# Building the first attention head inside the in-projection, and storing keys ahead of values

## The chip, the cores and the metric

The kernel runs on one core of a Trainium2 chip. The metric is the device time of one launch, in microseconds (us). The engines named below are TensorE (PE), VectorE (DVE), ScalarE (ACT), GpSimd (POOL) and SyncE (SP), which here only issues DMA.

## The reference

Two post-norm encoder layers work on a prompt of 1024 rows and a sample of 32 rows, 1024 columns wide. Cut to what matters here:

```python
u = layer_norm(x) * (1 + sc1) + sh1                       # sc1, sh1, g1, sc2, ... = silu(c) @ w_ada + b_ada
aq, ak, av, bq, bk, bv, cq, ck, cv, cf = split(u @ w_in)  # heads of 64: 6 of A (2 key heads), 5 of B, 5 of C
# A: window of own chunk and 2 before it, sink, relative bias; B: own chunk and 8 before it, bias; C: forget gates cf
o  = concat(group_rms(attn_a), group_rms(attn_b), group_rms(attn_c)) * g_out
x  = layer_norm(ALPHA * x + g1 * (o @ w_out)) * ln1_g + ln1_b
f  = square(relu((layer_norm(x) * (1 + sc2) + sh2) @ w1)) @ w2
x  = layer_norm(ALPHA * x + g2 * f) * ln2_g + ln2_b
# also returned: the newest key and value rows of every group, and the log forget values
```

## The kernel before

All products are made in three passes, high times high, low times high and high times low, where the high part is a float32 rounded for PE and the low part is the rest. Each layer is a row of stages, each a block with one program per engine; a stage opens for all engines when every engine has ended the one before. The order inside a stage is written out by hand, engine by engine, with semaphores between the engines. In the text, layer 0 is the first and layer 1 the second.

**The in-projection stage.** The weights come as 10 chunks (1 MB each) into two raw slots `w_raw0` and `w_raw1` of `WB` bytes; ACT makes the high part (`high_part`), POOL the low part (`low_parts`, L1058), which also counts the slot free in `raw_free`. Chunks 0 to 2 give the keys (6 tiles of `qk_t`), chunks 3 to 5 the values, chunks 6 to 9 the queries (8 tiles). The values are made in 27 steps j, nine row tiles t for each of three chunks (L1117); between them PE turns the keys back into rows, tile t = j // 3 in two halves (`turn_k`, L1095). DVE copies each value tile to `v_rows` (L1245) and each half of turned keys to the one buffer `k_stage` (L1253), which it may fill again only when the stores of the tile before it have landed (`b_kout`). PE may turn a half only when DVE has copied the same half of the tile before, and it starts the first query product when all value tiles are copied. DVE reads the query products with L1209, here called query reads 0 to 7.

In the same stage some conditioning columns are made: for tiles in `w_ada_v`, which has one buffer, SP loads the tile (`sp_conditions`, L283) once DVE has done with the last one, and DVE multiplies and sums it in two instructions (L292); tiles 8 and 9 are done after the turned keys t = 6 and t = 7. Others go through `w_ada_b`, loaded by ACT, multiplied on POOL (L1072) and summed on ACT.

SP's queue at the end of the values is: conditioning tile 8, key store 5, conditioning tile 9, weight chunk 7, then for each t the value store and, after every third one, a key store (6, 7, 8), then chunks 8 and 9 and, when the gate rows are made (L1302), two small stores (L1049). SP issues in order, so a wait holds all that is behind it.

**The attention stage.** There are 16 heads of 8 query tiles. Per tile PE makes scores (L1447), DVE adds the bias and finds the row maximum (`logits`, L1571), ACT takes the exponent, PE turns the result, ACT and DVE split it into two parts, PE multiplies by the values. Scores need the head's keys in parts (`keys_hi`, `keys_lo`) and queries in parts (`queries`); POOL makes them (L1409, L1411) and masks two corners of the bias that SP has loaded. For the first head the stage begins with ACT's table load (L235), ACT's high keys (L1499), DVE's low keys (L1543), while POOL makes queries, masks and the two value parts (L1423, L1425). Then DVE makes three constants: `minus_sink` (L1545), `ident_r` (L1547) and `causal_r` (L1548). PE waits for all of that, the two rounded constants included (`d_rounded`), though only the C heads use these in their scores.

Of the kernel before, what the change touches and what calls it, by code (L numbers as in the profile page):

```python
# [23 lines left out]
P = 128  # L24
# [42 lines left out]
def build(nc, io):  # L67
# [28 lines left out]
    with ExitStack() as ctx:  # L96
# [96 lines left out]
        ks_hi = [at(f"keys_hi{s}", D0 + 4096 * s, [P, SEQ], F32R) for s in range(2)]  # L193
        ks_lo = [at(f"keys_lo{s}", D0 + 8192 + 4096 * s, [P, SEQ], F32R) for s in range(2)]
# [3 lines left out]
        q_st = [at(f"queries{s}", W0 + 4096 * s, [P, SEQ], F32R) for s in range(2)]  # L198
        bias_h = [at(f"bias{s}", W0 + 8192 + 4096 * s, [P, SEQ]) for s in range(2)]
# [365 lines left out]
        GROUPS = ((0, 384), (384, 320), (704, 320))  # L565

# [357 lines left out]
        for l in range(DEPTH):  # L924
# [60 lines left out]

            with nc.Block() as block:
                @block.sync
                def _(sp):
# [51 lines left out]
                    sp_conditions(sp, "B", l, 9, 10)  # L1040
                    sp_weights(sp, l, 7, 1)
                    for t in range(NTT):
                        sp.wait_ge(b_ev, V_EV - NTT + t + 1)
                        store("v", t, v_tok[:, t, :], b_vout)
                        if t % 3 == 2:
                            store_k(6 + t // 3)
                    sp_weights(sp, l, 8, 2)
                    sp.wait_ge(b_rows, 3)
# [4 lines left out]
                def _(pool):  # L1053
# [24 lines left out]
                    for n in range(2, IN_CH):  # L1078
                        low_parts(n)
                        if n < 8:  # L1080
                            products(done, done + (4, 4, 3, 4, 4, 1)[n - 2])
                            done += (4, 4, 3, 4, 4, 1)[n - 2]

# [57 lines left out]
                def _(act):  # L1141
# [46 lines left out]
                    high_part(9)  # L1188

                @block.vector  # L1190
                def _(dve):
# [107 lines left out]
                    query(6)  # L1299
                    query(7)  # L1300
# [14 lines left out]
            span = {"a": 2, "b": 5, "c": NPT}  # L1315
# [12 lines left out]
            with nc.Block() as block:  # L1328
                @block.sync
                def _(sp):  # L1330
                    def bias(hn):
                        g, h = heads[hn][0:2]
                        if hn >= 2:
                            sp.wait_ge(d_lg, NPT * (hn - 1))
                        if g == "a":
                            dst, src = bias_h[hn % 2][:, 0:2 * P], bass.AP(scr_a.tensor, h * P * EXT_A + 127,
                                                                           [[EXT_A - 1, P], [1, 2 * P]])
                        elif g == "b":
                            dst, src = bias_h[hn % 2][:, 0:5 * P], bass.AP(scr_b.tensor, (l * BH + h) * (P * EXT_B) + 127,
                                                                           [[EXT_B - 1, P], [1, 5 * P]])  # L1340
                        else:
                            if h == 0:
                                sp.wait_ge(b_fout, 32)
                            dst, src = bias_h[hn % 2][:].rearrange("p (i t) -> p i t", t=P), \
                                bass.AP(scr_f.tensor, h * P, [[0, P], [CH * P, NPT], [1, P]])
                        sp.dma_start(dst, src).then_inc(d_bias[hn % 2], 16)

                    sp.wait_ge(b_bias, 16 * (BH + (AH if l == 0 else 0)))
                    bias(0)
# [26 lines left out]
                def _(pool):  # L1376
# [13 lines left out]
                    for hn, (g, h, qt, half, kt, vc, oc) in enumerate(heads):  # L1390
# [16 lines left out]
                        q = qk[a:a + 64, qt, 0:SEQ]  # L1407
                        hi = q_st[s][a:a + 64, :]
                        own.did(pool.tensor_copy(hi, q))  # L1409
                        own.settle()  # L1410
                        own.did(pool.tensor_tensor(q_st[s][64 - a:128 - a, :], q, hi.bitcast(F32), ALU.subtract), d_qb)  # L1411
                        if g != "c":
                            w = span[g] * P
                            pool.wait_ge(d_bias[s], 16 * (hn // 2 + 1))
                            own.did(pool.memset(bias_h[s][0:64, w - 64:w], -MASKED), d_mask)
                            own.did(pool.memset(bias_h[s][64:P, 0:64], -MASKED), d_mask)
                        if first_of[m] == hn:
# [4 lines left out]
                            own.settle()  # L1422
# [10 lines left out]
                def _(pe):  # L1433
                    def scores(n):
# [48 lines left out]
                    pe.wait_ge(d_rounded, 2)  # L1483
# [10 lines left out]
                def _(act):  # L1494
                    load_tables(act)
                    first = heads[0]
                    a0 = 64 * first[3]
# [39 lines left out]
                def _(dve):  # L1537
                    own = Own(dve, dve_step)
                    first = heads[0]
                    a0 = 64 * first[3]  # L1540
# [760 lines left out]
```

## Time and profile before

| | |
|---|---|
| median of three runs | 3206.3 us (3202.11 to 3210.19) |
| the profiled execution | 3209.08 us |
| its span, first to last instruction | 3207.3 us |
| PE busy | 2925.9 us, 91% |
| DVE, ACT, POOL busy | 1589.9, 874.6, 1514.6 us |
| mean granted TensorE clock | 0.935 |

A busy PE is not always a PE at its peak: its matmuls are pipelined, and its clock has two levels, 1.2 and 2.4 GHz, which the profile gives as a granted clock of 0.5 and 1. Times in the rows below are counted from the first instruction of the span. A row of a timeline gives the start, the duration, engine, line and operation, and in brackets how long the engine was idle before it and whose end it waited for.

### The profile page before, as it was taken

What the parts mean: (1) busy time and instruction counts of PE and PEld (TensorE: products, weight loads), DVE (VectorE), ACT (ScalarE), POOL (GpSimd) and SP (SyncE); (2) the same over time, 40 slices, a digit from 0 to 9 for tenths busy, and PEclk for the clock granted to TensorE, in tenths of its full rate; (3) what the DMA queues carried; (4) which work ended last, traced back from release to release, by engine and by line L of the source; (5) the groups of instructions that cost most, each with busy time, mean ns of one, the idle gap of its engine ahead of it and who ended that gap; (6) DMA issues with size and microseconds to landing.
All of it is one profiled execution on the core that took longest, in us unless ns stands there. A gap on an engine that the chain in (4) does not pass through costs nothing. (4 is left out here: it accounts for less than half of the span.)

```text
span 3207.3 us, 46999 instructions
## 1 busy us (share of the span) xinstructions
PE 2925.9 (91%) x18646; PEld 2794.3 (87%) x18646; DVE 1589.9 (50%) x3213; ACT 874.6 (27%) x1710; POOL 1514.6 (47%) x680
## 2 busy tenths in 40 slices
PE   5999899787899999999979998987979999999993
PEld 5999789565899999999979897985759999999993
DVE  6552677457433333333675418765654333333347
ACT  1331476325200110011253317653341010011001
POOL 2693596125334343434339818942434343434334
PEclk6999899889899999999769999997989999999996
DMA  5451211422111111110534402113211111111112
GB/s 227 163 171 54 76 45 44 141 85 77 59 47 44 47 39 52 39 52 26 201 146 148 170 16 88 50 49 143 101 61 53 40 50 41 50 42 41 51 43 92
DMA packets 117351, 253.63 MB, mean 79 GB/s; under 512 B 42564, under 2 KB 78952, under 8 KB 103700
## 3 DMA queue, kind: packets, MB, share of 16 engines
q1 hardware_dynamic: 110868, 228.58, 20.8%
q10 hardware_dynamic: 6336, 23.07, 2.0%
q8 instruction: 94, 1.54, 0.2%
q14 instruction: 53, 0.43, 0.0%
HBM read 217.19 MB, written 42.19 MB: 81 GB/s over the span
## 5 line engine op out<-in xcount | busy, mean ns | idle before, releaser
L378 PE MATMUL psum<-u_hi,w_hi 128*128 128x352 f32 x2016 | 650.7, 323 | 3.6 <-DVE v_rows L1245 3.6
L378 PE MATMUL psum<-u_lo,w_hi 128*128 128x352 f32 x2016 | 651.8, 323 | 0.0
L378 PE MATMUL psum<-u_hi,w_lo 128*128 128x352 f32 x2016 | 650.9, 323 | 0.0
L2168 DVE SCALAR_TENSOR_TENSOR acc_t<-psum,mods,acc_t 128x704 f32<-128x704 f32 x720 | 376.0, 577 | 275.2 <-PE psum L378 275.2
L378 PE MATMUL psum<-h_hi,w_lo 128*128 128x352 f32 x1536 | 495.3, 322 | 0.0
L378 PE MATMUL psum<-h_lo,w_hi 128*128 128x352 f32 x1536 | 495.0, 322 | 0.0
L378 PE MATMUL psum<-h_hi,w_hi 128*128 128x352 f32 x1536 | 494.3, 322 | 0.0
L357 POOL CAST w_hi<-w_raw 128x2048 fp32r<-128x2048 f32 x72 | 136.3, 1893 | 656.5 <-DVEq L2161 357.4
L2151 DVE TENSOR_TENSOR h_relu<-h_relu 128x1056 f32<-128x1056 f32 x64 | 112.2, 1753 | 634.3 <-ACT h_relu L2141 634.3
L378 PEld LDWEIGHTS psum<-u_hi,w_hi 128*128 128x128 f32 x2016 | 379.4, 188 | 4.9 <-issue 4.6
L378 PEld LDWEIGHTS psum<-u_lo,w_hi 128*128 128x128 f32 x2016 | 379.6, 188 | 0.0
L378 PEld LDWEIGHTS psum<-u_hi,w_lo 128*128 128x128 f32 x2016 | 379.0, 188 | 0.0
L2141 ACT ACTIVATE h_relu<-psum 128x1056 f32<-128x1056 f32 x64 | 67.4, 1052 | 1102.4 <-PE psum L378 1094.8
L359 POOL TENSOR_TENSOR w_lo<-w_raw,w_hi 128x2048 fp32r<-128x2048 f32 x72 | 358.9, 4984 | 5.8
L1072 POOL TENSOR_TENSOR ada_products<-w_ada_b,c_rows 128x1024 f32<-128x1024 f32 x88 | 238.6, 2745 | 130.0 <-DVE u_lo L499 96.9
L2088 POOL TENSOR_TENSOR h_lo<-h_relu,h_hi 128x1056 fp32r<-128x1056 f32 x64 | 158.2, 2472 | 283.1 <-ACT h_hi L2143 273.5
L378 PEld LDWEIGHTS psum<-h_hi,w_hi 128*128 128x128 f32 x1536 | 289.4, 188 | 0.0
L378 PEld LDWEIGHTS psum<-h_lo,w_hi 128*128 128x128 f32 x1536 | 289.1, 188 | 0.0
L378 PEld LDWEIGHTS psum<-h_hi,w_lo 128*128 128x128 f32 x1536 | 288.5, 188 | 0.0
L1479 PE MATMUL psum<-v_parts,probs_hi 128*128 128x128 f32 x840 | 198.3, 271 | 8.2 <-DVE o_head L1589 5.8
L1479 PE MATMUL psum<-v_parts,probs_lo 128*128 128x128 f32 x840 | 202.9, 277 | 0.0
L1579 DVE TENSOR_TENSOR probs_lo<-psum,probs_hi 128x512 fp32r<-128x512 f32 (+1 forms) x336 | 157.3, 488 | 89.2 <-ACT probs_hi L1526 84.2
(269 smaller groups left out, 5571.4 us busy)
## 6 DMA issues: line engine op xcount, KB each, us to landing
w_raw<-in_w_all SPq DMA_DIRECT2D x86, 1024.0 KB, 4.8
w_ada_b<-in_w_ada_t ACTq DMA_DIRECT2D x44, 512.0 KB, 3.5
w_ada_v<-in_w_ada_t SPq DMA_DIRECT2D x20, 512.0 KB, 3.3
row_tiles<-in_x_prompt SPq DMA_DIRECT2D x16, 512.0 KB, 12.7
scr_o<-o_head SPq DMA_DIRECT2D x32, 256.0 KB, 2.6
row_tiles<-scr_o SPq DMA_DIRECT2D x16, 512.0 KB, 16.0
x_between_norms<-row_tiles SPq DMA_DIRECT2D x16, 512.0 KB, 2.6
mlp_rows<-x_between_norms SPq DMA_DIRECT2D x16, 512.0 KB, 7.2
```

The lines of the kernel that those rows point to most:

```text
L357: pool.tensor_copy(hi[:, 0:c], raw[s][:, 0:c]).then_inc(pool_step, 1)
L359: pool.tensor_tensor(lo[:, 0:c], raw[s][:, 0:c], hi[:, 0:c].bitcast(F32), ALU.subtract).then_inc(pool_step, 1)
L378: mm = pe.matmul(out[:, b, :], w[s][:, c:c + P], a[:, k, b * NB:(b + 1) * NB], start=(k == 0 and w is w_hi and a is a_hi), stop=(k == n - ...
L1072: pool.tensor_tensor(ada_prod[c][:], ada_b[i % 2][:], c_rows[:, c, :], ALU.mult).then_inc(b_prod, 1)
L1479: mm = pe.matmul(psum[:, 6 + n % 2, 0:2 * HD], p[n % 2][:, b, :], v, start=(b == 0 and p is pt_hi), stop=(b == nb - 1 and p is pt_lo))
L1579: own.did(dve.tensor_tensor(pt_lo[n % 2][:, c:c + w, :], psum[:, 4 + g % 2, 0:w * P].rearrange("p (b c) -> p b c", c=P), pt_hi[n % 2][:, c ...
L2088: pool.tensor_tensor(h_lo[par][:, m, :], h_r[m][:], h_hi[par][:, m, :].bitcast(F32), ALU.subtract).then_inc(h_rdy, 1)
L2141: act.activation(h_r[m][:].rearrange("p (b c) -> p b c", c=NB), lin[m], ACT.Relu).then_inc(h_ev[m], 1)
L2151: dve.tensor_tensor(h_r[m][:], h_r[m][:], h_r[m][:], ALU.mult).then_inc(h_sqd, 1)
L2168: ins = dve.scalar_tensor_tensor(a, y, mods[:, 40 + m, c:c + 1], a, ALU.mult, ALU.add)
```

## The change

It has two parts. In the in-projection stage, SP issues each of key stores 6 to 8 ahead of the value store of the same t, and the load of conditioning tile 9 moves from in front of chunk 7 to behind the value store of t = 2.

The other part moves the making of the first head's keys, queries and bias from the attention stage to the end of the in-projection. Their buffers now lie in the two raw weight slots, free once the last chunks are split: ACT copies the high keys after its last weight split, DVE makes the low keys and both parts of the queries between query reads 6 and 7, SP loads the bias before it waits for the gate rows, and POOL masks it after its last split. In the attention stage POOL begins with the value parts, and PE waits for the rounded constants only at the first C head. POOL's order in the head loop gets waits on its own queries and masks. The low keys and queries of the other slot keep their makers and lie elsewhere.

```diff
@@ buffers
-        ks_hi = [at(f"keys_hi{s}", D0 + 4096 * s, [P, SEQ], F32R) for s in range(2)]
-        ks_lo = [at(f"keys_lo{s}", D0 + 8192 + 4096 * s, [P, SEQ], F32R) for s in range(2)]
+        ks_hi = [at(f"keys_hi{s}", (W0, D0)[s], [P, SEQ], F32R) for s in range(2)]
+        ks_lo = [at(f"keys_lo{s}", (W0, D0)[s] + 4096, [P, SEQ], F32R) for s in range(2)]
...
-        q_st = [at(f"queries{s}", W0 + 4096 * s, [P, SEQ], F32R) for s in range(2)]
-        bias_h = [at(f"bias{s}", W0 + 8192 + 4096 * s, [P, SEQ]) for s in range(2)]
+        q_st = [at(f"queries{s}", (W0 + WB, D0 + 8192)[s], [P, SEQ], F32R) for s in range(2)]
+        bias_h = [at(f"bias{s}", (W0 + WB, D0 + 8192)[s] + 4096, [P, SEQ]) for s in range(2)]
@@ new helpers
+        def load_bias(sp, l, hn):
...
+            sp.dma_start(dst, src).then_inc(d_bias[hn % 2], 16)
+
+        def mask_bias(pool, hn):
+
+            s, w = hn % 2, span[heads[hn][0]] * P
+            pool.wait_ge(d_bias[s], 16 * (hn // 2 + 1))
+            pool.memset(bias_h[s][0:64, w - 64:w], -MASKED).then_inc(d_mask, 1)
+            pool.memset(bias_h[s][64:P, 0:64], -MASKED).then_inc(d_mask, 1)
@@ in-projection stage
+            a_first = 64 * heads[0][3]
+            first_keys = qk[a_first:a_first + 64, Q_TILES + heads[0][4], 0:SEQ]
@@ its SP queue
                     store_k(5)
-                    sp_conditions(sp, "B", l, 9, 10)
                     sp_weights(sp, l, 7, 1)
                     for t in range(NTT):
                         sp.wait_ge(b_ev, V_EV - NTT + t + 1)
-                        store("v", t, v_tok[:, t, :], b_vout)
                         if t % 3 == 2:
                             store_k(6 + t // 3)
+                        store("v", t, v_tok[:, t, :], b_vout)
+                        if t == 2:
+                            sp_conditions(sp, "B", l, 9, 10)
                     sp_weights(sp, l, 8, 2)
+                    sp.wait_ge(b_bias, 16 * (BH + (AH if l == 0 else 0)))
+                    sp.wait_ge(raw_free, IN_CH + 2)
+                    load_bias(sp, l, 0)
                     sp.wait_ge(b_rows, 3)
@@ its POOL program, at the end
+                    mask_bias(pool, 0)
@@ its ACT program, at the end
                     high_part(9)
+                    act.wait_ge(b_ev, K_EV)
+                    act.wait_ge(raw_free, IN_CH + 1)
+                    for a in (a_first, 64 - a_first):
+                        act.activation(ks_hi[0][a:a + 64, :], first_keys, ACT.Copy).then_inc(d_first_hi, 1)
@@ its DVE program
                     query(6)
+                    for i, a in enumerate((a_first, 64 - a_first)):
+                        dve.wait_ge(d_first_hi, i + 1)
+                        dve.tensor_tensor(ks_lo[0][a:a + 64, :], first_keys, ks_hi[0][a_first:a_first + 64, :].bitcast(F32),
+                                          ALU.subtract).then_inc(d_first, 1)
+                    dve.wait_ge(raw_free, IN_CH + 2)
+                    dve.wait_ge(b_ev, V_EV + 1)
+                    q, hi = qk[a_first:a_first + 64, heads[0][2], 0:SEQ], q_st[0][a_first:a_first + 64, :]
+                    cond.did(dve.tensor_copy(hi, q))
+                    cond.settle()
+                    dve.tensor_tensor(q_st[0][64 - a_first:128 - a_first, :], q, hi.bitcast(F32), ALU.subtract).then_inc(d_qb, 1)
                     query(7)
@@ attention stage, SP
-                    sp.wait_ge(b_bias, 16 * (BH + (AH if l == 0 else 0)))
-                    bias(0)
                     bias(1)
@@ attention stage, POOL, per head
+                        if hn >= 1:
...
+                            pool.tensor_tensor(q_st[s][64 - a:128 - a, :], q, hi.bitcast(F32), ALU.subtract).then_inc(d_qb, 1)
+                            pool.wait_ge(d_qb, hn + 1)
+                            if g != "c":
+                                mask_bias(pool, hn)
+                                pool.wait_ge(d_mask, 2 * (hn + 1))
...
-                            own.settle()
                             own.did(pool.tensor_copy(hi, v))
@@ attention stage, PE
                             pe.wait_ge(d_qb, hn + 1)
+                            if hn == AH + BH:
+                                pe.wait_ge(d_rounded, 2)
...
-                    pe.wait_ge(d_rounded, 2)
                     scores(0)
@@ attention stage, ACT
-                    for a in (a0, 64 - a0):
-                        act.activation(ks_hi[0][a:a + 64, :], qk[a0:a0 + 64, Q_TILES + first[4], 0:SEQ], ACT.Copy)\
-                            .then_inc(d_first_hi, 1)
@@ attention stage, DVE
-                    for i, a in enumerate((a0, 64 - a0)):
-                        dve.wait_ge(d_first_hi, i + 1)
-                        dve.tensor_tensor(ks_lo[0][a:a + 64, :], qk[a0:a0 + 64, Q_TILES + first[4], 0:SEQ],
-                                          ks_hi[0][a0:a0 + 64, :].bitcast(F32), ALU.subtract).then_inc(d_first, 1)
                     own.did(dve.tensor_scalar(minus_sink[:], sink[:], -1.0, None, ALU.mult))
```

## Rows read from the trace of the kernel before

**Rows 1.** The page, part 1: busy time, share of the span, instructions, by engine.

```profile
PE 2925.9 (91%) x18646; PEld 2794.3 (87%) x18646; DVE 1589.9 (50%) x3213; ACT 874.6 (27%) x1710; POOL 1514.6 (47%) x680
```

**Rows 2.** Timeline of PE: start, us, what, idle before it; layer 0, layer 1.

```profile
240.63 0.82 PE L1095 MATMUL psum<-ident,qk_t 128*32 128x128 f32 x3 [5.68 <-DVE k_stage L1253]
...
248.20 0.40 PE L378 MATMUL psum<-u_hi,w_hi 128*128 128x352 f32 x1 [1.67 <-DVE v_rows L1245]
...
1817.33 0.82 PE L1095 MATMUL psum<-ident,qk_t 128*32 128x128 f32 x3 [4.46 <-DVE k_stage L1253]
...
1825.29 0.40 PE L378 MATMUL psum<-u_hi,w_hi 128*128 128x352 f32 x1 [1.94 <-DVE v_rows L1245]
```

**Rows 3.** Timeline of DVE, layer 0, end of the value products.

```profile
216.45 0.43 DVE L1245 COPY v_rows<-psum 128x258 f32<-128x258 f32 x1 [2.44 <-PE psum L1117]
...
220.00 0.55 DVE L1253 COPY k_stage<-psum 128x384 f32<-128x384 f32 x1
...
222.32 5.49 DVE L292 CUSTOM_DVE_ANT_0 ada_products_v<-w_ada_v,c_rows 128x1024 f32<-128x1024 f32 x1
...
240.01 0.56 DVE L1253 COPY k_stage<-psum 128x384 f32<-128x384 f32 x1 [11.29 <-DMA out_p_b_k<-k_stage]
...
241.29 1.76 DVE L292 CUSTOM_DVE_ANT_0 ada_products_v<-w_ada_v,c_rows 128x1024 f32<-128x1024 f32 x1
...
247.65 0.40 DVE L1245 COPY v_rows<-psum 32x258 f32<-32x258 f32 x1
```

**Rows 4.** Timeline of SP's DMA queue, layer 0, same stretch: issue, us to issue.

```profile
211.79 0.43 SPq L1005 DMA_DIRECT2D out_p_b_k<-k_stage  x1
...
227.91 0.34 SPq L283 DMA_DIRECT2D w_ada_v<-in_w_ada_t  x1
...
230.29 0.48 SPq L1005 DMA_DIRECT2D out_p_c_k<-k_stage  x1
```

**Rows 5.** Timeline of all engines, layer 0, last query read to first logits.

```profile
341.44 1.26 DVE L1209 TENSOR_SCALAR qk_t<-psum 128x1056 f32<-128x1056 f32 x1 [10.74 <-PE psum L378]
...
344.20 1.28 ACT L235 ACT_TABLE_LOAD   x1 [47.51 <-PEq L986]
...
346.58 3.71 DVE L1543 TENSOR_TENSOR keys_lo<-qk_t,keys_hi 64x1024 fp32r<-64x1024 f32 x2 [3.30 <-ACT keys_hi L1499]
...
349.30 2.04 POOL L1425 TENSOR_TENSOR v_parts<-v_rows,v_parts 128x512 fp32r<-128x512 f32 x1
...
350.32 1.04 DVE L1545 TENSOR_SCALAR minus_sink<-sink 128x6 f32<-128x6 f32 x1
...
351.54 1.06 DVE L1548 TENSOR_SCALAR causal_r<-causal 128x128 fp32r<-128x128 f32 x1
...
352.59 2.35 POOL L1411 TENSOR_TENSOR queries<-qk_t,queries 64x1024 fp32r<-64x1024 f32 x1
...
352.65 0.58 PE L1447 MATMUL psum<-keys_hi,queries 128*128 128x256 f32 x1 [11.36 <-DVE causal_r L1548]
...
353.63 0.48 DVE L1571 CUSTOM_DVE_ANT_0 logits<-psum,bias,minus_sink 128x256 f32<-128x256 f32 x1 [1.04 <-PE psum L1447]
```

**Rows 6.** The same timeline, layer 1: the first score.

```profile
1931.28 0.58 PE L1447 MATMUL psum<-keys_hi,queries 128*128 128x256 f32 x1 [11.36 <-DVE causal_r L1548]
```

**Rows 7.** Landing times: the key stage's view; DMA issues (count, KB, median us).

```profile
DMA to landing us min/median/max: 1.5/2.1/9.2
...
w_ada_v<-in_w_ada_t SPq DMA_DIRECT2D x2, 512.0 KB, 3.8
```

**Rows 8.** Stretches: PE, PEld, DVE, ACT, POOL busy, granted clock, DMA share, GB/s.

```profile
1826.00:1828.00 2.00, 2.00 (x9) 2.00 (x8) 0.00 (x0) 0.00 (x0) 0.00 (x0) 0.50 0.66 224
...
352.00:358.00 6.00, 5.05 (x21) 4.61 (x22) 3.63 (x13) 2.93 (x10) 3.15 (x4) 0.50 1.07 363
...
358.00:364.00 6.00, 5.76 (x45) 5.12 (x44) 5.05 (x21) 5.03 (x18) 3.41 (x2) 0.98 0.19 52
```

**Rows 9.** Timeline of POOL, layer 0: the split of chunk 7.

```profile
260.25 4.63 POOL L1058 TENSOR_TENSOR w_lo<-w_raw,w_hi 128x2048 fp32r<-128x2048 f32 x1
```

More of the change, by code:

```diff
@@ L565, in build @@
         GROUPS = ((0, 384), (384, 320), (704, 320))
+        span = {"a": 2, "b": 5, "c": NPT}
+        def load_bias(sp, l, hn):
+            g, h = heads[hn][0:2]
+            if g == "a":
+                dst, src = bias_h[hn % 2][:, 0:2 * P], bass.AP(scr_a.tensor, h * P * EXT_A + 127,
+                                                               [[EXT_A - 1, P], [1, 2 * P]])
+            elif g == "b":
+                dst, src = bias_h[hn % 2][:, 0:5 * P], bass.AP(scr_b.tensor, (l * BH + h) * (P * EXT_B) + 127,
+                                                               [[EXT_B - 1, P], [1, 5 * P]])
+            else:
+                if h == 0:
+                    sp.wait_ge(b_fout, 32)
+                dst, src = bias_h[hn % 2][:].rearrange("p (i t) -> p i t", t=P), \
+                    bass.AP(scr_f.tensor, h * P, [[0, P], [CH * P, NPT], [1, P]])
+            sp.dma_start(dst, src).then_inc(d_bias[hn % 2], 16)
[4 more added lines that the diff above has]
+            pool.memset(bias_h[s][64:P, 0:64], -MASKED).then_inc(d_mask, 1)
         NORM_DVE, NORM_ACT, NORM_POOL = (0, 3, 5, 8), (1, 4, 6), (2, 7)
@@ L1314, in build @@
             first_of = {m: min(n for n in range(NH) if key_head[n] == m) for m in range(NK)}
-            span = {"a": 2, "b": 5, "c": NPT}
             items = [(hn, i) for hn in range(NH) for i in reversed(range(NPT))]
@@ L1331, in bias @@
                     def bias(hn):
-                        g, h = heads[hn][0:2]
                         if hn >= 2:
                             sp.wait_ge(d_lg, NPT * (hn - 1))
[L1335 to L1346, printed above, removed]
-                    sp.wait_ge(b_bias, 16 * (BH + (AH if l == 0 else 0)))
-                    bias(0)
+                        load_bias(sp, l, hn)
                     bias(1)
@@ L1406, in _ @@
                             pool.wait_ge(d_sc, NPT * (hn - 1))
-                        q = qk[a:a + 64, qt, 0:SEQ]
-                        hi = q_st[s][a:a + 64, :]
-                        own.did(pool.tensor_copy(hi, q))
-                        own.settle()
[L1411 to L1416, printed above, removed]
+                        if hn >= 1:
+                            q = qk[a:a + 64, qt, 0:SEQ]
+                            hi = q_st[s][a:a + 64, :]
+                            own.did(pool.tensor_copy(hi, q))
+                            own.settle()
+                            pool.tensor_tensor(q_st[s][64 - a:128 - a, :], q, hi.bitcast(F32), ALU.subtract).then_inc(d_qb, 1)
[3 more added lines that the diff above has]
+                                pool.wait_ge(d_mask, 2 * (hn + 1))
                         if first_of[m] == hn:
@@ L1421, in _ @@
                                 pool.wait_ge(d_pv, NPT * (last_of[m - 2] + 1))
-                            own.settle()
                             own.did(pool.tensor_copy(hi, v))
@@ L1495, in _ @@
                     load_tables(act)
-                    first = heads[0]
-                    a0 = 64 * first[3]
-                    for a in (a0, 64 - a0):
-                        act.activation(ks_hi[0][a:a + 64, :], qk[a0:a0 + 64, Q_TILES + first[4], 0:SEQ], ACT.Copy)\
-                            .then_inc(d_first_hi, 1)
                     act.activation(q_smp[:], qk[:, 0:Q_TILES, SEQ:T], ACT.Copy)
@@ L1538, in _ @@
                     own = Own(dve, dve_step)
-                    first = heads[0]
-                    a0 = 64 * first[3]
-                    for i, a in enumerate((a0, 64 - a0)):
-                        dve.wait_ge(d_first_hi, i + 1)
-                        dve.tensor_tensor(ks_lo[0][a:a + 64, :], qk[a0:a0 + 64, Q_TILES + first[4], 0:SEQ],
-                                          ks_hi[0][a0:a0 + 64, :].bitcast(F32), ALU.subtract).then_inc(d_first, 1)
                     own.did(dve.tensor_scalar(minus_sink[:], sink[:], -1.0, None, ALU.mult))
```

## The prediction, made before the change was run

> **What bounds the kernel now.** I read the views in this order: busy time by engine, then the stretches in which TensorE (PE) is not working, then who ended each of those waits. PE is busy for 91% of the span [rows 1], so a change pays by what it takes out of PE's idle or half-clock time, and what it saves on VectorE (DVE) or GpSimd (POOL) alone pays nothing. The change touches two places, each once per layer.
>
> The first is the end of the value part of the in-projection. In layer 0 PE stands still for 5.68 us in front of a key transpose, until a key-stage copy on DVE is done, and again for 1.67 us in front of the first query product; in layer 1 it is 4.46 and 1.94 us [rows 2]. The copy is late because DVE stands 11.29 us until a key store has landed [rows 3]. On SyncE's (SP's) queue one sees why: that store (t = 6) was ready once its copy ended at 220.55 [rows 3], but SP issued nothing from 212.2 to 227.9; it sat in front of the load of conditioning tile 9, which waits until DVE has used tile 8 (second product done at 222.32 + 5.49 = 227.81). Then it issued that load, the 1 MB weight chunk 7 and three value stores, and only at 230.29 the key store [rows 4].
>
> The second is the start of attention. The last DVE read of a query product starts at 341.44, the attention stage opens at 344.20, and PE's first score comes at 352.65 after 11.36 us of idling [rows 5]. The chain between is: table load and high keys on ScalarE (ACT), low keys on DVE (2 instructions, 3.71 us), three small constants on DVE, then PE. Layer 1 has the same 11.36 us [rows 6].
>
> **The change part by part.**
>
> *Key stores ahead of value stores.* SP no longer waits on tile 9 before the value stores. Store t = 6 can go out at about 220.6 and, with the median landing of 2.1 us, is there at 222.7; even with the slowest, 9.2 us [rows 7], it is there at 229.8, against a need at 227.81 plus two copies, some 228.7. So the 11.29 us go. What is late next? Two paths run to the first query product:
> - PE: it came to rest at 240.63 - 5.68 = 234.95. Left are a transpose group (0.82 us at half clock, so 0.41), one value tile (tiles are 2.44 + 0.43 = 2.87 us apart [rows 3]), its copy of 0.43 and a hand-over of 248.20 - 248.05 = 0.15: 234.95 + 0.41 + 2.87 + 0.58 = 238.8.
> - DVE: tile 9 is issued at 227.91 as before, because it still waits for tile 8; it lands 3.8 us later [rows 7], at 231.7. From the start of tile 9's products to the end of the last value copy took 248.05 - 241.29 = 6.8 us [rows 3]: 238.5.
>
> I take the later, 238.8, against 248.20: 9.4 us. Both paths are within 0.3 us of each other, so any delay on DVE's shows in full. If tile 9 landed as late as the slowest key store (9.2 us), DVE would end at 227.91 + 9.2 + 6.8 = 243.9 and the gain would be 4.3 us; that is my lower end. In layer 1 PE came to rest at 1817.33 - 4.46 = 1812.87; the same 3.9 us give 1816.8 against 1825.29, 8.5 us. There the granted clock also fell to 0.50 (1.2 GHz) just after the query products had begun, following the 1.94 us wait [rows 8]; without the wait at least half of that 2 us slice, 1.0 us, comes back: 9.5 us. Together 18.9, from 8.6 (twice 4.3) to 19.6 (0.7 more where half-clock time goes on beyond that slice).
>
> Chunk 7's load goes out some 15 us earlier, at about 212.3 instead of after 227.91, behind the key store of 211.79 [rows 4]. What it costs lies on POOL, whose conditioning loads share the DMA engines with it; PE needs chunk 7 only two query products in, and its split, ending at 264.88 [rows 9], moves up with the waits it hangs on. I cost it at nothing. If the cover were gone, POOL's lateness would come through DVE's tile products, which is the lower end above.
>
> *First head built earlier.* ACT makes the high keys after its last weight split, while PE still has several query products to run. DVE gets two key subtractions, a query copy and a query subtraction between query reads 6 and 7, where it is idle for 10.74 us [rows 5]. The pair of key subtractions took 3.71 us while POOL was busy; four at that price are 7.4 us, so they fit, and the price is nothing. Uncovered, each us beyond 10.74 would delay the stage by one us. POOL's two bias memsets and SP's bias load also fall in this stretch; neither queue has anything due before DVE's last gate row. In the attention stage ACT keeps its table load, but nothing of the first score waits for it.
>
> So the first score can start as the stage opens, at 344.2 to 344.4. The end that counts is the first logits on DVE, at 353.63, 0.98 us after the first score [rows 5]. In front of them DVE still has the three constants. Before, a 128x6 operation took 1.04 us: it started at 350.32 and ended with POOL's value split (349.30 + 2.04 = 351.34); the last constant took 1.06 us beside the next POOL instruction [rows 5]. After, these constants start in the same moment as POOL's value split. If they slip in ahead of it or between its instructions, scores decide: 344.3 + 0.98 + 0.2 = 345.5, a gain of 8.1 us. If the last one stands behind the whole split, a copy (1.06 us, as POOL's next copy held the last constant) and the subtraction of 2.04 plus some 0.2 of hand-over, logits start at 347.5 and the gain is 6.1. I take 7.3, near the middle, since the row shows DVE getting its turn when POOL's instruction ends. Two layers: 14.6, from 12.2 to 16.2.
>
> The Trainium skill, page "SBUF — State Buffer", section "Who interferes with whom", says that DVE and GpSimd share one pair of ports, that whichever instruction starts first keeps it to its end, and that a DVE cast or a tensor_scalar can want it. The 128x6 row agrees with that. By that rule alone, with POOL first at the opening of the stage, the gain is the 6.1 us per layer, the second rival below.
>
> *The other edits.* POOL's added waits in the head loop wait for its own instruction just issued; behind them are the value split or the normalising of an earlier head. POOL loses the first head's queries and masks, so head 1's queries, which ended at 352.59 + 2.35 = 354.94 [rows 5], come earlier by the first head's, a copy and a subtraction at 1.06 + 2.35 = 3.4 us; their first use, seven tiles after the first logits, moves by 6 to 8 us. I take them as in time, or late by about 2 us, which the range holds. The wait on the rounded constants moves to the first C head, when they are long done. Both count as nothing.
>
> **The sum.** 18.9 + 14.6 = 33.5 us. The profiled execution took 3209.08 us (span 3207.3), 2.8 us above the median of the runs shown, so 3175.6 by its own time and 3206.3 - 33.5 = 3172.8, say 3173, by the median. With all lower ends it is 8.6 + 12.2 = 20.8, or 3185.5; with all upper ends 19.6 + 16.2 = 35.8, or 3170.5.
>
> **The rivals.**
> 1. *The wait only moves.* DVE stands for tile 9, or chunk 7's early load delays POOL's long instructions and with them DVE's products. For it: DVE's path is 0.3 us short of PE's, and one product took 5.49 us beside POOL where another took 1.76 [rows 3]. Against: SP's queue is nearly empty then. Gain 8.6 + 14.6 = 23.2: 3183.
> 2. *Constants behind the value split.* Gain 18.9 + 12.2 = 31.1: 3175; with head 1's queries 2 us late in each layer, 3179.
> 3. *The key store was not what held PE.* If PE waits there for something that the view puts down wrongly, only the second part counts: 3206.3 - 14.6 = 3192. Against: both waits name DVE's copies, and DVE's names the store.
> 4. *Slower.* The clock. After each long wait PE restarts at 1.2 GHz: the clock is 0.50 over 352 to 358 [rows 8]. If, with a score begun early and then starved by DVE, the clock stayed low on into attention, every us of PE work there would cost one more. To eat the 16.7 us gained in a layer, about 33 us would have to run at half clock; above that the kernel is slower, and at 40 us per layer it stands at 3206.3 - 33.5 + 40 = 3213. Against: attention kept PE busy enough to bring the clock back within 6 us of its restart even after an 11 us pause. The Trainium skill, page "TensorE: Matmul & The Clock Gate", section "HAM oscillation — how this bites in real kernels", tells of a kernel that fell back to half clock at each pause of a loop; that is this rival, and the rows at 352 to 358 show one such fall, not a repeated one.
>
> **How the numbers follow.** Forecast 3173: 0.60; rival 1: 0.17; rival 2: 0.13; rival 3: 0.06; rival 4: 0.03; the last 0.01 is unforeseen. The range takes in the forecast's bounds and rivals 1 and 2: 3167 (upper ends, less the 3 to 4 us by which the runs shown differ) to 3187. A measurement here can tell about 0.3%, 9.6 us, from no change. Every case but the slower one, and a part of rival 3 in which the second part shrinks too, gains more than that: faster 0.92, within 0.3% 0.05, slower 0.03.
>
> **What would show it.** Right: DVE's copy of key stage t = 7 without a DMA wait; PE's idle before the first query product under 1 us in both layers; PE's idle between in-projection and first score about 3 us; DVE's four new instructions done well before the last query read; the three constants ended 1.4 to 3.3 us after the stage opens. Wrong: a new wait of DVE on tile 9, PE waiting at head 1 for queries, or half clock that lasts beyond the first head.

## The result, and the profile after

| | before | after |
|---|---|---|
| median, six runs each | 3206.9 us (3202.11 to 3210.19) | 3193.2 us (3190.82 to 3196.74) |
| the profiled execution, its span | 3209.08, 3207.3 us | 3192.17, 3189.7 us |
| PE busy | 2925.9 us, 91% | 2930.8 us, 92% |
| mean granted clock | 0.935 | 0.935 |

The ratio is 0.9960, with a 95% interval of 0.9947 to 0.9972: the change gains 13.7 us where 33.5 were forecast, and ends above the range of 3167 to 3187. Heads are counted from 0 below: heads 0 to 5 are A heads, so "the sixth head" is head 5, and head 6 is the first B head.

Both parts of the change did their work. Here is the timeline of the changed kernel, layer 0, from the end of the values to the first logits:

```profile
220.02 0.33 SPq L1033 DMA_DIRECT2D out_p_c_k<-k_stage  x1
...
227.25 0.34 SPq L283 DMA_DIRECT2D w_ada_v<-in_w_ada_t  x1
...
227.99 0.55 DVE L1290 COPY k_stage<-psum 128x384 f32<-128x384 f32 x1
...
231.23 1.61 DVE L292 CUSTOM_DVE_ANT_0 ada_products_v<-w_ada_v,c_rows 128x1024 f32<-128x1024 f32 x1 [1.90 <-DMA w_ada_v<-in_w_ada_t]
...
238.19 0.40 PE L378 MATMUL psum<-u_hi,w_hi 128*128 128x352 f32 x1 [0.38 <-DVE v_rows L1282]
...
320.62 2.46 DVE L1339 TENSOR_TENSOR keys_lo<-qk_t,keys_hi 64x1024 fp32r<-64x1024 f32 x2
...
331.43 1.26 DVE L1246 TENSOR_SCALAR qk_t<-psum 128x1056 f32<-128x1056 f32 x1 [6.39 <-PE psum L378]
...
334.38 0.35 PE L1479 MATMUL psum<-keys_hi,queries 128*128 128x256 f32 x1 [3.10 <-PEq L1014]
...
334.89 1.24 POOL L1455 TENSOR_TENSOR v_parts<-v_rows,v_parts 128x512 fp32r<-128x512 f32 x1
...
335.02 1.20 DVE L1568 TENSOR_SCALAR causal_r<-causal 128x128 fp32r<-128x128 f32 x1
...
336.14 0.47 DVE L1591 CUSTOM_DVE_ANT_0 logits<-psum,bias,minus_sink 128x256 f32<-128x256 f32 x1
```

The key store goes out at 220.02 instead of 230.29 [rows 4], the key-stage copy no longer waits [rows 3], and the first query product starts at 238.19 after 0.38 us of idling, against 248.20 [rows 2]. From the last query read to the first logits it is 336.14 - 331.43 = 4.71 us, against 353.63 - 341.44 = 12.19 [rows 5]. What comes last in front of these logits is still a constant: `causal_r` starts 0.13 us behind POOL's value split, takes 1.20 us and ends within 0.1 us of it. At the first logits of layer 0 the changed kernel leads by 17.5 us.

The lead is then lost inside the attention. Read at the first logits of each head, it is 17.5 us at head 0 and still 16.2 at head 6, then 10.9 at head 7 and 6.8 at head 8; at the end of the attention 6.3 are left. In layer 1 it is 26.2 at head 0, 22.6 at head 6 and 13.2 at head 8. The timeline of the changed kernel around that place:

```profile
389.81 2.37 POOL L1443 TENSOR_TENSOR queries<-qk_t,queries 64x1024 fp32r<-64x1024 f32 x1
...
392.28 0.47 PE L1479 MATMUL psum<-keys_hi,queries 128*128 128x512 f32 x1 [0.37 <-issue]
...
392.44 0.15 POOL L590 MEMSET bias<- 64x64 f32 x1
392.65 0.61 POOL L1453 CAST v_parts<-v_rows 128x512 fp32r<-128x512 f32 x1
...
400.48 2.37 POOL L1433 TENSOR_TENSOR keys_lo<-qk_t,keys_hi 64x1024 fp32r<-64x1024 f32 x1
...
400.53 2.34 DVE L1616 TENSOR_TENSOR denominator<-denominator,exp_sink 128x8 f32<-128x8 f32 x1
...
404.48 1.30 PE L1495 MATMUL psum<-ident,logits 128*128 128x128 f32 x5 [1.95 <-DVE probs_lo L1599]
```

The timeline of the kernel before, at the addition of the third head and then at the same place:

```profile
384.14 1.66 DVE L1596 TENSOR_TENSOR denominator<-denominator,exp_sink 128x8 f32<-128x8 f32 x1
...
405.98 2.36 POOL L1411 TENSOR_TENSOR queries<-qk_t,queries 64x1024 fp32r<-64x1024 f32 x1
...
408.44 0.47 PE L1447 MATMUL psum<-keys_hi,queries 128*128 128x512 f32 x1 [0.29 <-issue]
...
408.60 0.15 POOL L1416 MEMSET bias<- 64x64 f32 x1
...
408.87 0.61 POOL L1423 CAST v_parts<-v_rows 128x512 fp32r<-128x512 f32 x1
...
416.69 0.16 DVE L1596 TENSOR_TENSOR denominator<-denominator,exp_sink 128x8 f32<-128x8 f32 x1
...
416.71 2.40 POOL L1402 TENSOR_TENSOR keys_lo<-qk_t,keys_hi 64x1024 fp32r<-64x1024 f32 x1
```

The addition is the last step of each A head: it adds the sink's share to the sums of the exponents, 8 columns wide. Before, it started 0.02 us ahead of POOL's second low-key split and took 0.16 us. After, the split started 0.05 us ahead, and the addition ended with it, at 402.87, 2.34 us long; in layer 1 it is 2.35 us at 1970.29. DVE's split of the probabilities is queued behind it, and PE waits 1.95 us for that. What follows is read in the stretches of the changed kernel (the columns are those of [rows 8]):

```profile
402.00:404.00 2.00, 0.52 (x5) 0.38 (x4) 1.97 (x5) 0.24 (x1) 1.83 (x2) 1.00 0.00 0
404.00:408.00 4.00, 3.52 (x17) 3.56 (x18) 2.62 (x10) 1.93 (x6) 3.66 (x6) 0.51 0.00 0
408.00:412.00 4.00, 4.00 (x22) 4.00 (x21) 1.09 (x4) 1.08 (x3) 3.71 (x4) 0.50 0.24 55
412.00:416.00 4.00, 4.00 (x18) 3.71 (x17) 1.59 (x4) 1.23 (x5) 3.84 (x3) 0.50 0.31 92
416.00:420.00 4.00, 4.00 (x18) 3.71 (x17) 2.50 (x7) 1.91 (x6) 3.75 (x3) 0.50 0.00 0
420.00:424.00 4.00, 3.46 (x23) 3.17 (x23) 2.10 (x7) 2.15 (x6) 2.68 (x5) 0.86 0.01 4
```

Behind the wait the granted clock stands at 0.50, the 1.2 GHz level, until about 421, and from the end of the wait at 404.48 on PE is busy without a gap in it: 17 us at half clock. This is the theory for the experiments: **the held addition, and the clock behind it, took the lead back.**

### The profile page after: what moved, and what is told of

It reads as the page before. It is cut to its first block and busy times, and to the rows that moved or that the text cites. A ratio compares the mean times of both kernels' runs of the same rounds, so it can differ in the third digit from the quotient of the medians.

```text
span 3189.7 us, 47041 instructions
## 1 busy us (share of the span) xinstructions
PE 2930.8 (92%) x18646; PEld 2799.0 (88%) x18646; DVE 1599.9 (50%) x3217; ACT 873.6 (27%) x1710; POOL 1507.3 (47%) x676
## 5 line engine op out<-in xcount | busy, mean ns | idle before, releaser
L1511 PE MATMUL psum<-v_parts,probs_hi 128*128 128x128 f32 x840 | 206.9, 279 | 7.6 <-DVE o_head L1609 5.5
L1511 PE MATMUL psum<-v_parts,probs_lo 128*128 128x128 f32 x840 | 212.1, 286 | 0.0
```

What stands on the lines that cost most here:

```text
L1511: mm = pe.matmul(psum[:, 6 + n % 2, 0:2 * HD], p[n % 2][:, b, :], v, start=(b == 0 and p is pt_hi), stop=(b == nb - 1 and p is pt_lo))
```

## The experiments

The kernel before was run beside each group, with medians of 3204.7 to 3205.0 us. Differences between two kernels of this section are differences of medians; an estimate from the intervals given is that each is known to some 5 to 8 us.

**The addition without a partner to wait for.** Denominators and sink shares lie in one tile, and a reduction over the pair takes the place of the addition.

```diff
-        den = keep("denominator", [P, 2 * NPT])
-        esk = keep("exp_sink", [P, 2 * NPT])
+        den_esk = keep("denominator_and_sink", [P, 2, 2 * NPT])
+        den, esk = den_esk[:, 0, :], den_esk[:, 1, :]
+        total = keep("denominator_total", [P, 2 * NPT])
...
-                                own.did(dve.tensor_tensor(den[:, c], den[:, c], esk[:, c], ALU.add))
+                                own.did(dve.tensor_reduce(total[:, c], den_esk[:, :, c].rearrange("p a b -> p b a"), AX_X, ALU.add))
```

In the changed kernel:

> The changed kernel; the sum of denominator and exp_sink at the end of each of the six first heads is made by a VectorE reduction over one tile that holds both, in place of an addition of two tiles. Nothing else moves. Theory A (the addition of two SBUF tiles waits for GpSimd's key split, TensorE then idles, and the granted clock falls): in the changed kernel the addition took 2.34 us at 400.53 and 2.35 us at 1970.29 where its neighbours take 0.16, TensorE waited 1.95 us behind it, the clock stood at 0.50 until about 421, and the lead over the kernel before fell from 16.2 to 6.8 us and from 22.6 to 13.2 us. With a reduction of about 0.2 us the lead stays: 9.4 us in each layer, and 2.5 to 4 us in each layer for the held addition of the third head (1.76 and 1.79 us), 24 to 27 us in all: about 3168 us. Theory B (heads 6 and 7 are slow for another reason: GpSimd's new waits on its own instructions, or the different time at which its splits fall): the time stays at 3193, within 3 us.

Measured: 3170.7 us (3168.62 to 3174.42), ratio 0.9894 (0.9877 to 0.9910); a single further run of this kernel took 3170.1 us. All twelve reductions took 0.16 us. The sixth head's, in the timeline of this kernel:

```profile
402.60 0.16 DVE L1617 TENSOR_REDUCE denominator_total<-denominator_and_sink 128x8 f32<-128x16 f32 x1
```

The stretch behind it:

```profile
404.00:408.00 4.00, 3.81 (x34) 3.59 (x33) 2.78 (x10) 2.44 (x7) 3.75 (x3) 1.00 0.00 0
```

The clock stays at 1.00 in heads 6 and 7, and 22.5 us come back. Theory B falls. This kernel is faster than both.

In the kernel before:

> The kernel before, with the same reduction in place of the addition. Theory A: before, one addition of layer 0 took 1.66 us and was followed by 8 us at about half clock, and two of layer 1 took 0.90 and 0.95 us with the clock staying at 1.00: so 3 to 4 us in layer 0 and up to 2 us in layer 1 come back, about 3202 us, and the changed kernel with the reduction stands some 34 us below this one, as was forecast for the change alone. Theory B: no change, 3207 us.

Measured: 3201.7 us (3198.75 to 3203.81), ratio 0.9992 (0.9982 to 1.0002). That fits theory A's 3202, but alone it can't be told from no change. With no addition held in either kernel, the change is worth 3201.7 - 3170.7 = 31.0 us, from which the 33.5 forecast can't be told apart.

**Wait or clock.** The held addition stays; PE is given work in the wait.

```diff
+                            if n == NPT * AH + 3 and c == 0:
+                                pe.wait_ge(d_rounded, 2)
+                                for r in range(16):
+                                    pe.matmul(psum[:, 3, 384:512], ident_r[:], causal_r[:], start=True, stop=True)
                             if g >= 2:
                                 pe.wait_ge(d_lo, g - 1)
```

> The changed kernel, held addition and all; 16 matmuls of 128 columns on constants are added on TensorE at the place where it waits 1.95 us for the probabilities behind the held addition of the sixth head (some 1.8 us at 0.11 each). Their products go to columns that nobody reads. Theory A, with the clock as the larger part of the price: the wait stays lost but TensorE is not idle in it, the clock stays at 1.00 in heads 6 and 7, and 9.4 less 1.95 us come back in each layer: 15 us, about 3178 us. If the clock falls for another reason than that idle time, the matmuls are of no use: 3193 to 3197 us.

Measured: 3179.1 us (3177.33 to 3180.16), ratio 0.9920 (0.9904 to 0.9937). PE's filling, in the timeline of this kernel:

```profile
402.74 1.95 PE L1495 MATMUL psum<-causal_r,ident_r 128*128 128x128 f32 x16
```

The stretch behind it:

```profile
404.00:408.00 4.00, 3.74 (x34) 3.49 (x32) 3.03 (x12) 2.44 (x7) 3.74 (x5) 1.00 0.00 0
```

The addition of the sixth head is held as before (2.37 us at 400.92), so the probabilities come no earlier, yet 14.1 us are back. So of the 9.4 us lost there in each layer, about 7 are the half clock that follows PE's idle time, and some 2 the wait itself.

**The same hold-up without POOL.** Behind the reduction of the sixth head, VectorE gets work that nobody reads; first four instructions, then two.

```diff
+                            if hn == AH - 1:
+                                for r in range(4):
+                                    dve.tensor_reduce(spare[:, r:r + 1], qk[:, 0, 0:448], AX_X, ALU.add)
```

> The kernel with the reduction (3170.7 us), and behind the reduction of the sixth head four VectorE reductions of 448 elements that nobody reads, some 0.5 us each, so 2 us in each layer: VectorE is held as long as by the held addition, and no port is in it. Theory A (what costs is that VectorE is held about 2 us there: TensorE idles behind it and then runs at half clock): 9.4 us in each layer, about 3189 us, with the clock at 0.50 in heads 6 and 7. If it is GpSimd that is slowed by the shared port, or the place of its splits, and the clock only goes with that: at most the 2 us of each layer, 3171 to 3175 us.

Measured: 3186.4 us (3184.49 to 3189.43), ratio 0.9948 (0.9931 to 0.9964), 15.7 us above the kernel with the reduction. In the timeline of this kernel the four together are:

```profile
398.61 2.20 DVE L1622 TENSOR_REDUCE spare<-qk_t 128x1 f32<-128x448 f32 x4
```

The stretch behind them:

```profile
404.00:408.00 4.00, 3.94 (x21) 3.78 (x21) 2.11 (x9) 1.41 (x5) 3.54 (x6) 0.51 0.00 0
```

> The same with two of the four reductions, 1 us in each layer. The kernel before had additions of 0.90 and 0.95 us in layer 1 with the clock at 1.00 behind them: if 1 us of VectorE is not enough, 0 to 1 us in each layer, 3170 to 3173 us. If the price goes with the length of the hold-up, half of the 18.8 us: about 3180 us.

Measured: 3174.4 us (3170.92 to 3175.73), ratio 0.9905 (0.9889 to 0.9922), 3.7 us above. The two, in the timeline of this kernel:

```profile
399.46 1.14 DVE L1622 TENSOR_REDUCE spare<-qk_t 128x1 f32<-128x448 f32 x2
```

The stretch behind them:

```profile
404.00:408.00 4.00, 3.85 (x34) 3.72 (x34) 2.79 (x12) 2.07 (x8) 3.57 (x6) 1.00 0.00 0
```

The longer hold-up makes PE wait 1.83 us for the probabilities, the shorter one 0.78, where it is 0.59 in the kernel with the reduction alone. So 2.20 us on DVE cost 7.8 us a layer, at half clock, somewhat less than the 9.4 expected. For 1.14 us it is 1.8 a layer, with the clock up; that lies within the intervals of the two kernels and is not clear of nothing. A hold-up of DVE of some 2 us does it with no POOL instruction in its way, and the price is not in proportion to the length: half the hold-up costs much less than half.

**Each part alone.** Two kernels, each with one half of the change: SP's new order on the kernel before, and the first head's early building with SP's old order. Their edits are the hunks of the diff shown above.

> The kernel before with the new order of SyncE's queue alone: key stores ahead of value stores and the load of conditioning tile 9 behind the third value store; the first head is built where it was. The forecast's term for it is 18.9 us (9.4 and 9.5); GpSimd and VectorE enter the attention as before, so no new addition is held: about 3186 us. If the order was not what gave the gain of the value part: 3203 or more.

Measured: 3185.9 us (3185.12 to 3187.71), ratio 0.9942 (0.9926 to 0.9959). The addition of the sixth head slips in ahead of the split, as before; the timeline of this kernel:

```profile
406.77 0.16 DVE L1597 TENSOR_TENSOR denominator<-denominator,exp_sink 128x8 f32<-128x8 f32 x1
...
406.80 2.38 POOL L1403 TENSOR_TENSOR keys_lo<-qk_t,keys_hi 64x1024 fp32r<-64x1024 f32 x1
```

> The changed kernel with SyncE's old order: the first head is built in the in-projection, and the wait at the end of the values stays. The forecast's term for it is 14.6 us. Theory A: this part alone shifts VectorE and TensorE against GpSimd in the attention, so the additions of the third and sixth heads are held and 19 to 25 us go: 3204.7 less 14.6 and plus 19 to 25, 3209 to 3215 us, slower than before. If the held additions do not come from this part: about 3190 us.

Measured: 3211.8 us (3202.31 to 3218.41), ratio 1.0020 (1.0010 to 1.0030): a little slower than before, as theory A wants. Its sixth head's addition took 2.38 us; the timeline of this kernel:

```profile
411.62 2.37 POOL L1432 TENSOR_TENSOR keys_lo<-qk_t,keys_hi 64x1024 fp32r<-64x1024 f32 x1
411.63 2.38 DVE L1615 TENSOR_TENSOR denominator<-denominator,exp_sink 128x8 f32<-128x8 f32 x1
```

The first head's part with the reduction:

> The first head alone (SyncE's old order, 3211.8 us), with the reduction in place of the addition. Theory A: with no addition held, this part is worth the forecast's 14.6 us against the kernel before with the same reduction (3201.7 us): about 3187 us; and against 3211.8 us the reduction gives 24 us. If the first head itself costs time in the attention in another way: above 3195 us.

Measured: 3190.8 us (3188.02 to 3194.14), ratio 0.9957 (0.9940 to 0.9973): 10.9 us below the kernel before with the reduction, between the two numbers expected. In its trace the first logits stand 4.71 us behind the last query read, as in the changed kernel, so about 15 us are gained there over two layers. Whether 4 of them go again later is not shown: the runs spread over some 6 us, and the two profiled executions, 3202.46 and 3188.02 us, are 14.4 apart.

**What shifted POOL against DVE.** The rows of the two kernels above hold the answer. PE's first score of head 6 starts 0.10 us after POOL's query split of that head in both, so DVE is tied to that split: from its end to the addition it is 8.35 us in both (408.34 to 416.69, 392.18 to 400.53). From the same end to POOL's own second key split it is 8.37 before and 8.30 after. The difference lies between the second memset and the value split: 408.60 to 408.87 before, 392.44 to 392.65 after. There the change waits for POOL's own memsets first and for an earlier head's products second; before, it was the other way round. Two kernels change nothing but that. (The "sixth-counted query split" of the first text is that of head 6.)

```diff
                                 mask_bias(pool, hn)
-                                pool.wait_ge(d_mask, 2 * (hn + 1))
+                                if first_of[m] != hn:
+                                    pool.wait_ge(d_mask, 2 * (hn + 1))
...
                                 pool.wait_ge(d_pv, NPT * (last_of[m - 2] + 1))
+                            if hn >= 1 and g != "c":
+                                pool.wait_ge(d_mask, 2 * (hn + 1))
                             own.did(pool.tensor_copy(hi, v))
```

> The changed kernel with its additions as they are; only GpSimd's wait for its own two memsets stands behind the wait for the earlier head's products again, next to the value split, as in the kernel before. Theory A1 (this place decides): from the end of the sixth-counted query split (392.18 before the change's edit is undone) VectorE reaches the addition 8.35 us later in both kernels, since TensorE starts the first B head on that split; GpSimd reaches its second key split 8.37 us later in the kernel before and 8.30 in the changed one, because the gap from the second memset to the value split is 0.27 us in the one and 0.21 in the other. So in the changed kernel GpSimd is there 0.05 us ahead of the addition, before 0.02 us behind it. With the wait back, GpSimd comes 0.06 us later, the sixth head's addition takes 0.16 us, and 9.4 us in each layer come back: about 3174 to 3176 us. Theory A2 (the new places of the tiles or VectorE's and TensorE's earlier start set it, not this wait): the addition stays at 2.34 us and the time at 3193.

Measured: 3176.3 us (3172.89 to 3178.08), ratio 0.9908 (0.9891 to 0.9924). The timeline of this kernel:

```profile
392.79 0.15 POOL L590 MEMSET bias<- 64x64 f32 x1
393.07 0.61 POOL L1456 CAST v_parts<-v_rows 128x512 fp32r<-128x512 f32 x1
...
400.88 0.16 DVE L1619 TENSOR_TENSOR denominator<-denominator,exp_sink 128x8 f32<-128x8 f32 x1
...
400.93 2.39 POOL L1433 TENSOR_TENSOR keys_lo<-qk_t,keys_hi 64x1024 fp32r<-64x1024 f32 x1
```

And in the kernel before:

```diff
+                            own.settle()
                             if m >= 2:
                                 pool.wait_ge(d_pv, NPT * (last_of[m - 2] + 1))
-                            own.settle()
                             own.did(pool.tensor_copy(hi, v))
```

> The kernel before, in which nothing but the order of GpSimd's two waits ahead of the value split is turned round: first for its own memsets, then for the earlier head's products, as in the changed kernel. Theory A1: the value split comes 0.06 us sooner behind the memsets, the second key split passes the addition of the sixth head, which is held for some 2.3 us in both layers, and 9.4 us go in each: about 3222 to 3225 us, slower than the kernel before. Theory A2: no difference, 3204 to 3207 us.

Measured: 3223.0 us (3221.95 to 3226.49), ratio 1.0060 (1.0043 to 1.0077): slower, by two waits that change places. The timeline of this kernel:

```profile
407.52 0.15 POOL L1416 MEMSET bias<- 64x64 f32 x1
407.74 0.61 POOL L1423 CAST v_parts<-v_rows 128x512 fp32r<-128x512 f32 x1
...
415.58 2.36 POOL L1402 TENSOR_TENSOR keys_lo<-qk_t,keys_hi 64x1024 fp32r<-64x1024 f32 x1
...
415.63 2.35 DVE L1596 TENSOR_TENSOR denominator<-denominator,exp_sink 128x8 f32<-128x8 f32 x1
```

A stretch behind it:

```profile
420.00:424.00 4.00, 4.00 (x22) 4.00 (x21) 1.72 (x7) 1.36 (x4) 3.63 (x6) 0.50 0.00 0
```

The gap is 0.27 to 0.28 us with the old order of the waits and 0.21 to 0.22 with the new one, in either kernel, and at head 6 it alone decides who comes first. Theory A2 falls on both sides. Why the order makes 0.06 us stays open.

The third head's additions are another matter. With the waits back they still take 1.79 and 1.80 us, as they do with the first head's part alone (1.80 and 1.79); with SP's order alone they take 1.67 and 0.98, as before (1.66 and 0.95). So they lengthen with the first head's part and not with this wait; what in that part does it was not separated. Against the trace of the kernel before with the reduction, the kernel with the waits back loses 2.8 and 3.2 us from head 3 to head 4.

**The low clock at the start of the attention.** The kernel with the reduction, with 24 matmuls behind the last query product and 14 behind the first two scores.

```diff
+                    pe.wait_ge(b_ev, V_EV + 7)
+                    for r in range(24):
+                        pe.matmul(psum[:, 6, 256:384], u_hi[:, 0, 0:P], w_hi[1][:, 0:P], start=True, stop=True)
...
                     for k in range(LAST + 3):
+                        if k == 1:
+                            for r in range(14):
+                                pe.matmul(psum[:, 6, 256:384], q_st[0][:, 0:P], ks_hi[0][:, 0:P], start=True, stop=True)
```

> The changed kernel with the reduction (3170.7 us), and on TensorE 24 matmuls of 128 columns behind the last query product and 14 behind the first two scores, which nobody reads: they lie where TensorE waits 3.1 and 1.6 us at the start of the attention. In the changed kernel the clock stands at 0.50 for some 5 us behind those waits, in which TensorE has work all the time. If the clock falls there because TensorE was idle, it stays up and 2 to 3 us come back in each layer: 3165 to 3167 us. If the clock falls all the same, or TensorE is not what sets the pace there: 3170 to 3172 us.

Measured: 3175.3 us (3173.51 to 3176.81), ratio 0.9903 (0.9886 to 0.9920), 4.6 us above the kernel without the filling and above both expectations, though the two intervals overlap. The clock does stay up at the start, as this stretch of it shows, so the fall there comes from PE's idle time too:

```profile
338.00:342.00 4.00, 3.54 (x30) 3.19 (x29) 3.28 (x13) 3.53 (x12) 2.11 (x3) 1.00 1.00 331
```

But the time is not gained. The first score of head 3 now stands 2.56 us, where it stood 1.26 in the kernel without the filling, until POOL has split the queries of that head (360.42 + 2.34). POOL is late since it waited 4.83 us for the bias of head 2. The timeline of this kernel:

```profile
350.57 0.14 POOL L590 MEMSET bias<- 64x64 f32 x1 [4.83 <-DMA bias<-scr_bias_a]
...
360.42 2.34 POOL L1447 TENSOR_TENSOR queries<-qk_t,queries 64x1024 fp32r<-64x1024 f32 x1
...
362.86 0.35 PE L1483 MATMUL psum<-keys_hi,queries 128*128 128x256 f32 x1 [2.56 <-issue]
```

So in this kernel head 3 is held by POOL, and a PE that is faster before it only waits longer. And behind that wait the clock falls after all: it is 0.50 from 364 to 366, and in layer 1, behind a wait of 2.49 us, 0.50 from 1927 to 1929. Against the trace of the kernel before with the reduction, the filled kernel gains 1.5 and 1.4 us up to head 1 and loses 3.5 in each layer from there to head 4. The kernel without the filling loses 2.8 there in layer 0, where its clock falls too, and nothing in layer 1, where PE has no such wait and the clock stays at 1.00. So what the filling gives at the start is lost again at head 3; whether more than that is lost, the medians can't tell.

## Why the prediction missed

*Key stores ahead of value stores: right.* 18.9 us forecast, 18.9 measured for this part alone (3204.8 to 3185.9), closer than the runs can tell. DVE did stand for tile 9, but only 1.90 us, and PE's path and DVE's met at 238.2 where 238.8 and 238.5 were worked out (0.66 us of that is an earlier start: tile 9 is issued at 227.25 against 227.91 [rows 4]).

*First head built earlier: right in size up to the first logits, in part by luck.* 7.3 us a layer forecast; 12.19 - 4.71 = 7.5 measured. The 7.3 was a middle between a last constant that slips in ahead of POOL's value split (8.1) and one that stands behind it (6.1). It stood behind it; but POOL's copy and split took 0.61 and 1.24 us, not the 1.06 and 2.04 that the sum used. The kernel before has the same pair at 0.61 and 1.19 us at head 3. DVE's four new instructions took 2.46 + 0.69 + 1.22 = 4.4 us, not 7.4, and 6.39 us of idling were left. With no addition held, this part is worth 10.9 us by the medians, where 14.6 were forecast; that difference is not clear of noise. Head 1's queries were in time. What came late on POOL was the bias of head 2, for which it waited 3.14 us in layer 0 and 1.67 in layer 1, and behind that the queries of head 3; the forecast has no term for it, and what it costs was not separated by a run of its own.

*The step that failed: "The other edits. POOL's added waits in the head loop wait for its own instruction just issued ... Both count as nothing."* The sentence looked at how long POOL would wait, and that was right: nothing. It did not look at what the new order of the waits does to the moment at which the instructions behind them start. Moved alone, they cost 18.1 us in the kernel before, and moved back they give 16.9 us in the changed one. In all, held additions cost the changed kernel 22.5 us and the kernel before some 3; with none held, the change is worth 31.0 of the 33.5 us forecast. Of the 22.5, about 17 go with the waits at the sixth head. The rest fits the third head's additions, 1.66 and 0.95 us before, 1.76 and 1.79 after, which the forecast did not look at either.

*Rival 4 came near.* Its price was nearly right: by it, 17 us at half clock would cost 8.5 us, and the filling gave back about 7 a layer. It looked for the loss behind the first score, where the clock stood at 0.50 from 336 to 342 and then came back. The loss came at head 6, from a two-microsecond hold-up of DVE that no row of the kernel before showed at that place. But the trace of before had the addition of 1.66 us, shown above, among neighbours of 0.16, and the clock stood at 0.50 from 390 to 394 behind it: that was the row to read.

*Rivals 1 to 3.* Rivals 1 and 3 did not come: PE's idle before the first query product is 0.38 and 0.47 us, and the key store was what held PE. Rival 2's event did come, as said above, with a shorter value split than it reckoned with, and so without its loss.

The Trainium skill, page "SBUF — State Buffer", sections "Who interferes with whom" and "Summary: rules for kernel authors", says that a DVE instruction with two inputs in SBUF contends with a GpSimd instruction that reads SBUF, that the later one blocks until the first has finished, and that a tensor_reduce never contends on trn2. The runs agree: the addition took 2.34 us beside a split of 2.37, and twelve reductions took 0.16 each. The prediction weighed this rule at the start of the attention, where three constants met one split, and not at the ends of the heads, where a 0.16 us instruction meets POOL six times in each layer.

## What to carry to other kernels

When two engines run side by side and one can hold up the other, read the longest duration of each small instruction, not only its mean: here a spread from 0.16 to 2.34 us was a collision, and a shift of 0.06 us from semaphores alone turned it on and off. Take such an instruction out of reach of the collision before judging a change; here that gave more than the change itself, and a half of the change that looked like a loss (3211.8 us) turned out a gain of 10.9 us. Where PE is kept busy, price a wait of PE with the half-clock time behind it: at head 6, 2 us of waiting cost 9. That time differs from place to place, so read it from the trace.

## What the runs showed of the hardware

- A 128x8 addition of two SBUF tiles on DVE was held until a POOL instruction that had started before it ended, up to 2.38 us instead of 0.16; a reduction over the same numbers was never held (12 of 12 at 0.16 us).
- Two waits in front of one POOL instruction cost 0.06 us more or less by their order: 0.27 against 0.21 us from the second memset's start to the copy that begins the value split.
- After PE had stood 1.95 us, the clock was at 0.50 for some 17 us, while PE was busy without a gap; with PE filled through the same time it stayed at 1.00, and behind a DVE hold-up of 1.14 us, with a PE wait of 0.78, it stayed at 1.00 as well. Behind a wait of 2.56 us at another place the fall was short: 0.83, 0.50 and 0.81 in the three stretches of 2 us from 362 to 368.
